# Gated attention in a four-head block: values as the stationary operand, outputs with value columns on partitions, the norm's factor applied behind the projection

## The chip, the cores and the metric

The kernel runs on one core of one Trainium2 chip. The metric is the device time of one execution in microseconds (us). Engines are named as in the profile: PE (TensorE matmuls), PEld (its weight loads), DVE (VectorE), ACT (ScalarE), POOL (GpSimd), SP (SyncE, which issues the large DMAs).

## What is computed

Two blocks run one after the other on 512 tokens of 1024 columns: a block with three branches, and a block of depth 2 whose first layer is an S5 layer beside a convolution. The second layer of the latter, the gated linear attention of four heads (256 key columns and 512 value columns each), is what changes. The reference, cut to it:

```python
g = log_sigmoid(lr @ w_gate_up + b_gate) / 16                 # per key column
# o_t = q_t S_t,  S_t = diag(exp(g_t)) S_{t-1} + k_t^T v_t    (per head, causal)
o = gla_chunked(heads(q) * 256 ** -0.5, heads(k), heads(v), heads(g))
o = rms_norm(o, norm_g)           # per token and head, over the 512 value columns
y = (o.reshape(512, 2048) * silu(r)) @ od_w_out
x = x + rms_norm(y, norm_post[1])
```

The kernel writes the recurrence as masked scores times values: with tokens in four tiles of 128, output tile t is the sum over tiles s ≤ t of scores(s, t) times values(s), ten products of tiles per head. The norm divides a token's 512 outputs by one number, so this number may also be applied after the linear projection.

## The kernel before

Precision: nearly every large product is made of three, with both operands split into a high part (written as fp32r) and the rest (also fp32r): high·high, high·low, low·high. A product of the two halves is one matmul instruction of up to 512 moving columns. A few products (scores, transposes) use plain fp32; there each matmul call of scores is two instructions on PE, and a transpose is one. Weights come in chunks of two 128-row blocks by 512 columns into a ring of four slots (`WR`); ACT writes the high part (`WH`, L1013), DVE the rest (`WL`, L1562), and PE multiplies (L2402, inside `unit`; L2699 for the last projection).

Order: each engine's instructions stand in the program as the code writes them, and semaphores tie them. There is no scheduler. The code of one head is `head(h, last, first)`, once per engine. Head 0 stands by itself, heads 1 and 2 are a loop, head 3 (`last`) stands by itself and differs. PE's work of one head, in order, with its banks (A and B are four PSUM banks of 512 columns each):

1. Values into A, gates into B, values again, the silu gate's input R into B (`unit`, 512-column products of the projected weights).
2. Scores: within a tile into A[2] (L2734, fp32) and its off-diagonal corner into A[3] (L2738), then the six pairs of different tiles (L2764): pairs 0 to 3 into A[1], pairs 4 and 5 into B[3].
3. ACT and DVE turn the scores into high and low parts: `ATS`, `ATSH`, `ATSL` for the four diagonal tiles, `XSH`, `XSL` for the pairs.
4. In heads 0 to 2, PE first does chunk 0 of the next head's queries and keys into B. Then `attend(t)` (L2744) for t = 0 to 3: the stationary operand is a 128x128 tile of scores, the moving operand 512 columns of values, the output has tokens on partitions and value columns along them. That is 10 tile products, each of three instructions.
5. Norm: ACT squares each output tile with a running sum (L1461) and takes the root, DVE takes the reciprocal and writes the normed tile `ON`. PE transposes it, 16 transposes of 128x128 (L2804, in the last head L2774 in four parts between other work), so that value columns are on partitions. DVE multiplies by the silu gate `RR` (L2269, last head L2234), ACT and DVE split the product into `OH` and `OL`.
6. The remaining query and key chunks, then the projection through 512 rows of `od_w_out`, whose result DVE adds into `YO2` (L2282). In the last head `out_tile` (L2699) does the projection by token tile t and half u, and behind it stands the end of the kernel: `last_add` (L2295), weighing, squares on ACT, the final norm (L2309) and the output.

The tile t = 0 part of `attend` needs only the diagonal scores (`ats_lo`), the pairs' low parts are waited for by `xs_lo`.

Of the kernel before, what the change touches and what calls it, by code (L numbers as in the profile page):

```python
# [14 lines left out]
F32 = mybir.dt.float32  # L15
F32R = mybir.dt.float32r
U32 = mybir.dt.uint32
ALU = mybir.AluOpType
# [170 lines left out]
HSEQ_ACT, HSEQ_DVE = 6, 12  # L189

TILE_PAIRS = [(0, 1), (0, 2), (1, 2), (0, 3), (1, 3), (2, 3)]
# [37 lines left out]
def three_branch_s5_gla_kernel(nc, a, out):  # L229
    ctx = ExitStack()  # L230
    with ctx:
# [119 lines left out]
        KD1 = put("KD1", "R4", [2, TT, CHUNK], skip=8192)  # L351
        XSH = put("XSH", "R4", [6, P], F32R, skip=12288)
# [17 lines left out]
        XSL = put("XSL", "YH", [6, P], F32R, skip=8192)  # L370
        ATSH = put("ATSH", "YH", [TT, P], F32R, skip=12288)
        ATSL = put("ATSL", "YH", [TT, P], F32R, skip=14336)
# [3 lines left out]
        ON = put("ON", "YL", [TT, HV], skip=8192)  # L376
        KX = put("KX", "YL", [2, SEQ], skip=8192)
# [3 lines left out]
        def bank(name, m):  # L381
# [48 lines left out]
        lr_out, g_out, sc_out, xs_out, o_out, ot_out = (sem(n) for n in (  # L430
            "lr_out", "g_out", "sc_out", "xs_out", "o_out", "ot_out"))
        qk_copied, v_copied, r_copied = (sem(n) for n in (
            "qk_copied", "v_copied", "r_copied"))
        g_read, ats_copied, on_done, y2_add = (sem(n) for n in (
            "g_read", "ats_copied", "on_done", "y2_add"))
# [57 lines left out]
        def pair_scores(i):  # L493

            return A[1][:, i * P:(i + 1) * P] if i < 4 else B[3][:, (i - 4) * P:(i - 3) * P]

        pair_groups = ((A[1][:, :], slice(0, 4)), (B[3][:, 0:2 * P], slice(4, 6)))
# [249 lines left out]
        def _(pool):  # L747
# [208 lines left out]
            seq.inc(pool.memset(GU[:, :], 0.0))  # L956
            seq.wait()
# [13 lines left out]
        def _(act):  # L971
# [429 lines left out]
            def head(h, last, first=False):  # L1401
# [52 lines left out]
                act.activation(ATSH[:, :, :], ATS[:, :, :], ACT.Copy).then_inc(ats_hi, 1)  # L1454
                for i, (scores, pairs) in enumerate(pair_groups):
                    act.wait_ge(xs_out, h * 2 + (i + 1))
                    act.activation(XSH[:, pairs, :].rearrange("p s i -> p (s i)"), scores, ACT.Copy).then_inc(xs_hi, 1)

                def square(m):
                    act.wait_ge(o_out, h * 4 + (m + 1))  # L1460
                    act.activation(KE[:, m - 2, :] if last and m > 1 else junk[m], A[m], ACT.Square, accum_out=STAT[:, 0, m:m + 1]).then_inc(o_sq, 1)  # L1461

                def out_hi(which):
                    act.wait_ge(o_f, h * 4 + (which + 1))
                    part = tile_of(OH3, which), tile_of(RR, which)
                    if not last:
                        part = OH[:, which, :], RR[:, which, :]
                    act.activation(part[0], part[1], ACT.Copy).then_inc(o_hi, 1)

                if last:  # L1470
                    hsplit(n, QK_AT + 3, 1, loaded(h, QK_AT, last))

                    def norm(t):
                        square(t)
                        act.wait_ge(o_sq, h * 4 + (t + 1))
                        act.activation(STAT[:, 1, t:t + 1], STAT[:, 0, t:t + 1], ACT.Sqrt, scale=1.0 / HV,
                                       bias=EPS[:, 0:1]).then_inc(o_std, 1)
# [9 lines left out]
                hsplit(n, QK_AT + 3, 1, loaded(h, QK_AT, last))  # L1487
                for m in range(4):
                    square(m)
                act.wait_ge(o_sq, h * 4 + 4)  # L1490
                act.activation(STAT[:, 1, :], STAT[:, 0, :], ACT.Sqrt, scale=1.0 / HV, bias=EPS[:, 0:1]).then_inc(o_std, 1)
                hsplit(n, out_at(last), 2, loaded(h, out_at(last)))
                for m in range(4):
                    out_hi(m)
                if not last:
                    qk_out(n + 12, B)
                    hsplit(n, out_at(last) + 2, 2, loaded(h, out_at(last)))
# [22 lines left out]
        def _(dve):  # L1520
# [628 lines left out]

            def head(h, last, first=False):  # L2150
# [67 lines left out]
                dve.tensor_tensor(ATSL[:, :, :], ATS[:, :, :], ATSH[:, :, :].bitcast(F32), ALU.subtract).then_inc(ats_lo, 1)  # L2218
                for i, (scores, pairs) in enumerate(pair_groups):
                    dve.wait_ge(xs_hi, h * 2 + (i + 1))  # L2220
                    dve.tensor_tensor(XSL[:, pairs, :].rearrange("p s i -> p (s i)"), scores,
                                      XSH[:, pairs, :].rearrange("p s i -> p (s i)").bitcast(F32), ALU.subtract).then_inc(xs_lo, 1)
                for m in range(4):
                    scale_rr(m)
                if last:
                    def norm(t):
                        dve.wait_ge(o_std, h + t + 1)
                        seq.inc(dve.reciprocal(STAT[:, 3, t:t + 1], STAT[:, 1, t:t + 1]))
# [34 lines left out]
                if not last:  # L2263
                    hsplit(n, out_at(last), 2)
# [573 lines left out]
```

## Time and profile before

| | us |
|---|---|
| median of 3 runs (lowest, highest) | 1625.76 (1625.61, 1626.21) |
| profiled execution, its own time | 1627.62 |
| its span | 1625.9 |
| PE busy | 1609.1 (99%) |
| PEld busy | 1345.2 (83%) |
| DVE busy | 949.1 (58%) |
| ACT busy | 669.5 (41%) |

The page's second section gives 9 tenths or more for PE in 39 of 40 slices and 8 in the last, and the granted PE clock at 9 tenths or more (full) in all of them. The busy time of one matmul in the trace (about 390 ns for 512 columns) overlaps with the next, so the pace is read from the starts of neighbours, or from a stretch of the chain divided by its instructions. The same holds for DVE and ACT, whose instructions overlap by some 0.1 us.

### The profile page before, as it was taken

To read this page: it belongs to the slowest core of one execution; us is meant where nothing else is said; L and a number is where in the kernel's file an instruction comes from. 1 tells how busy PE (TensorE), PEld (TensorE's weight loads), DVE (VectorE), ACT (ScalarE), POOL (GpSimd) and SP (SyncE) were. 2 spreads that over 40 slices of the span, in tenths; PEclk is the share of its full clock that TensorE was granted. 3 is DMA by queue.
4 is the path that set the end of the run, shared out by engine and by line. 5 is a ranking of instruction groups with operands and counts; after the bars stand their busy time and mean duration, and the time that the engine had idled before them with its cause. 6 is when DMAs were issued, how large, how long until landed. Compare 5 with 4: busy or idle time off the path is not lost.

```text
span 1625.9 us, 19730 instructions
## 1 busy us (share of the span) xinstructions
PE 1609.1 (99%) x7746; PEld 1345.2 (83%) x7746; DVE 949.1 (58%) x1327; ACT 669.5 (41%) x941; POOL 203.9 (13%) x235
## 2 busy tenths in 40 slices
PE   9999999999999999999999999999999999999998
PEld 7888888888888888887898889887888888888887
DVE  4267274662235433456899999984474445454457
ACT  5333342253221223335454554568255435353254
POOL 4990000000000000002322221122000000000000
PEclk9999999999999999999999999999999999999999
DMA  8664643223433333233978987598423233222221
GB/s 254 170 171 134 164 118 95 79 85 117 145 102 92 103 91 95 100 96 105 293 163 212 190 193 201 118 209 212 149 66 93 71 98 92 61 70 90 82 74 65
DMA packets 152535, 207.92 MB, mean 128 GB/s; under 512 B 52303, under 2 KB 75523, under 8 KB 151811
## 3 DMA queue, kind: packets, MB, share of 16 engines
q1 hardware_dynamic: 133219, 174.74, 34.7%
q0 software_dynamic: 17568, 29.89, 11.0%
q10 hardware_dynamic: 1664, 2.13, 0.5%
q8 instruction: 57, 0.93, 0.2%
q14 instruction: 27, 0.22, 0.0%
HBM read 192.05 MB, written 14.68 MB: 127 GB/s over the span
## 4 chain that ended last, share of the span: by engine, by line
PE 80%; DVE 11%; DMA 4%; SPq 2%; ACT 2%; issue 1%; DVEq 0%; ACTq 0%
PE PS L2402 67%; PE PS L2380 3%; DVE TMP L1975 2%; SPq L591 2%; PE PS L2744 2%; DMA WR<-in_ev_w_in_dram 1%; PE PS L2472 1%; PE PS L2699 1%; DVE S L1957 1%; DVE SEGV L1912 1%; DVE FIX L1952 1%; DVE S L1917 1%; PE PS L2612 1%; DVE SEGV L1914 1%; DMA WL<-in_conv_w_pw_dram 1%
## 5 line engine op out<-in xcount | busy, mean ns | idle before, releaser
L2402 PE MATMUL PS<-HH,WH 128*128 128x512 f32 x1216 | 474.6, 390 | 2.1 <-DVE HL L1555 0.9
L2402 PE MATMUL PS<-HH,WL 128*128 128x512 f32 x1216 | 473.3, 389 | 0.0
L2402 PE MATMUL PS<-HL,WH 128*128 128x512 f32 x1216 | 473.1, 389 | 0.0
L987 ACT ACTIVATE WH<-WR 128x1024 fp32r<-128x1024 f32 x200 | 211.8, 1060 | 601.3 <-PE PS L2402 560.1
L1531 DVE TENSOR_TENSOR WL<-WR,WH 128x1024 fp32r<-128x1024 f32 x144 | 181.8, 1269 | 393.3 <-ACT WH L987 392.6
L2402 PEld LDWEIGHTS PS<-HH,WH 128*128 128x128 f32 x1216 | 228.3, 188 | 51.5 <-issue 3.6
L2402 PEld LDWEIGHTS PS<-HH,WL 128*128 128x128 f32 x1216 | 228.2, 188 | 47.5
L2402 PEld LDWEIGHTS PS<-HL,WH 128*128 128x128 f32 x1216 | 228.3, 188 | 47.1
L1975 DVE SCALAR_TENSOR_TENSOR TMP<-CP,PRM,TMP 128x512 f32<-128x512 f32 x232 | 155.2, 743 | 0.0
L2402 PE MATMUL PS<-WH,HH 128*128 128x512 f32 x320 | 126.9, 397 | 0.1
L2402 PE MATMUL PS<-YH,WH 128*128 128x512 f32 x320 | 125.0, 391 | 1.6 <-DMA WL<-in_conv_w_pw_dram 1.1
L2402 PE MATMUL PS<-WL,HH 128*128 128x512 f32 x320 | 125.1, 391 | 0.0
L2402 PE MATMUL PS<-WH,HL 128*128 128x512 f32 x320 | 125.1, 391 | 0.0
L2402 PE MATMUL PS<-YH,WL 128*128 128x512 f32 x320 | 124.5, 389 | 0.0
L2402 PE MATMUL PS<-YL,WH 128*128 128x512 f32 x320 | 124.5, 389 | 0.0
L1562 DVE TENSOR_TENSOR WL<-WR,WH 128x1024 fp32r<-128x1024 f32 x64 | 76.3, 1220 | 55.9 <-ACT WH L1013 55.8
L1013 ACT ACTIVATE WH<-WR 128x1024 fp32r<-128x1024 f32 x64 | 66.3, 1057 | 90.0 <-PE PS L2402 88.8
L2402 PEld LDWEIGHTS PS<-WH,HH 128*128 128x128 f32 x320 | 67.9, 212 | 13.4 <-issue 3.0
L2402 PEld LDWEIGHTS PS<-WH,HL 128*128 128x128 f32 x320 | 67.9, 212 | 10.5 <-issue 0.7
L2402 PEld LDWEIGHTS PS<-WL,HH 128*128 128x128 f32 x320 | 67.9, 212 | 10.1
L2402 PEld LDWEIGHTS PS<-YH,WH 128*128 128x128 f32 x320 | 60.1, 188 | 15.6 <-DVE YA L2007 1.7
L2402 PEld LDWEIGHTS PS<-YH,WL 128*128 128x128 f32 x320 | 60.1, 188 | 12.4
(385 smaller groups left out, 2086.8 us busy)
## 6 DMA issues: line engine op xcount, KB each, us to landing
WR<-in_w_in_dram SPq DMA_DIRECT2D x96, 512.0 KB, 3.7
WR<-in_od_w_in_dram SPq DMA_DIRECT2D x32, 512.0 KB, 3.9
WR<-in_ev_w_in_dram SPq DMA_DIRECT2D x24, 512.0 KB, 5.3
WL<-in_ev_w_in_dram POOLq DMA_DIRECT2D x24, 512.0 KB, 7.9
WR<-in_ev_w_in_dram SPq DMA_DIRECT2D x32, 256.0 KB, 3.3
WR<-in_ev_w_out_dram SPq DMA_DIRECT2D x16, 512.0 KB, 5.5
WR<-in_od_w_in_dram SPq DMA_DIRECT2D x32, 256.0 KB, 3.5
WR<-in_od_w_out_dram SPq DMA_DIRECT2D x16, 512.0 KB, 3.8
```

The source lines that it names most:

```text
L591: sp.dma_start(m[rows, :, cols], TMP[rows, 0, 0:64].unsqueeze(1).to_broadcast([64, PAIRS, 64])).then_inc(zeros_out, 16)
L987: act.activation(WH[:, n % RING, :, :], WR[:, n % RING, :, :], ACT.Copy).then_inc(w_hi, 1)
L1013: act.activation(WH[:, j % RING, :, :], WR[:, j % RING, :, :], ACT.Copy).then_inc(w_hi, 1)
L1531: dve.tensor_tensor(WL[:, s, :, :], WR[:, s, :, :], WH[:, s, :, :].bitcast(F32), ALU.subtract).then_inc(w_lo, SUM_TO - SUM_FROM + 1 if n = ...
L1562: dve.tensor_tensor(WL[:, s, :, :], WR[:, s, :, :], WH[:, s, :, :].bitcast(F32), ALU.subtract).then_inc(w_lo, 1)
L1912: first = seq.inc(dve.tensor_tensor(w1, LAM[:, 0:1, :].unsqueeze(3).to_broadcast(shape), now, ALU.mult))
L1914: second = seq.inc(dve.tensor_tensor(w2, LAM[:, 1:3, :].unsqueeze(3).to_broadcast(shape), now, ALU.mult))
L1917: third = seq.inc(dve.tensor_tensor(nxt, nxt, w1, ALU.add))
L1975: o = dve.scalar_tensor_tensor(CP[:, kt, CPAD:] if last else TMP[:, s, :], CP[:, kt, k:k + SEQ], w, TMP[:, s, :], ALU.mult, ALU.add)
L2380: mm = pe.matmul(out_banks[m], tok(acts(kt)[ai], m), (WH, WL)[wi][:, q, kk, :], start=(kt == 0 and i == 0), stop=(kt == KT - 1 and i == 2))
L2402: mm = pe.matmul(out_banks[m], st, mv, start=(kt == 0 and i == 0), stop=(kt == 2 * per - 1 and i == 2))
L2744: mm = pe.matmul(out, weights[wi], moving[ai], start=start and i == 0, stop=stop and i == 2, skip_group_check=True)
```

## The change

The product in `attend` is turned round. The stationary operand is now a 128x128 tile of values (128 value columns of token tile s), the moving operand the scores of tile s with every later tile, lying side by side in one row of blocks: `SH` and `SL` hold 13 blocks of 128 columns, diagonal and pairs together. For s = 0, 1, 2, 3 the moving operand has 512, 384, 256 and 128 columns. The output A[m] has value columns (block m) on partitions and all 512 tokens along them. The order of `TILE_PAIRS` is by s, and the pairs now go to B[2] and B[3], in three copies instead of two.

The transposes, `ON` and the norm ahead of them are gone. DVE multiplies A[m] by the silu gate at once (`gated`), ACT squares A[m] without a running sum, DVE adds the four squared blocks (`add_squares`, `sum_squares`, three additions), and four fp32 matmuls of 8 columns against a column of ones (`square_sums`, L2748 in the changed kernel) sum over partitions. ACT takes the root, DVE the reciprocal (`out_rstd`), and the factor is applied in the sum behind the projection: `tensor_tensor` becomes `scalar_tensor_tensor` with `STAT[:, 3, t]`.

The diff, cut to its core; its pieces are the buffers, then ScalarE (last head), VectorE, and TensorE (the last piece of it for heads 0 to 2):

```diff
-        XSH = put("XSH", "R4", [6, P], F32R, skip=12288)
+        SH = put("SH", "R4", [BLOCKS, P], F32R, skip=8192)
+        SL = put("SL", "YL", [BLOCKS, P], F32R, skip=4096)
...
-        pair_groups = ((A[1][:, :], slice(0, 4)), (B[3][:, 0:2 * P], slice(4, 6)))
+        pair_groups = ((0, B[2][:, 0:3 * P], slice(1, 4)), (1, B[3][:, 0:2 * P], slice(5, 7)), (1, B[3][:, 2 * P:3 * P], slice(9, 10)))
+        diagonal = slice(0, BLOCKS, 4)
...
-                    norm(0)
-                    norm(1)
-                    out_hi(0)
-                    norm(2)
-                    norm(3)
-                    for t in range(1, TT):
-                        out_hi(t)
+                    for m in range(4):
+                        out_hi(m)
+                        square(m)
+                    out_std(A[3])
                     return
...
+                hsplit(n, QK_AT + 3, 1)
+                def gated(m):
+                    dve.wait_ge(o_out, h * 4 + (m + 1))
+                    dve.tensor_tensor(RR[:, m, :], A[m], RR[:, m, :], ALU.mult).then_inc(o_f, 1)
+                def add_squares(m):
+                    dve.wait_ge(o_sq, h * 4 + (m + 2))
+                    return seq.inc(dve.tensor_tensor(junk[m], junk[m], junk[m + 1], ALU.add))
+                def sum_squares():
+                    seq.wait(add_squares(2))
+                    dve.tensor_tensor(junk[0], junk[0], junk[2], ALU.add).then_inc(sq_sum, 1)
...
-                        dve.tensor_tensor(YO2[:, t, u * NC:(u + 1) * NC], (A, B)[u][t], YO2[:, t, u * NC:(u + 1) * NC],
-                                          ALU.add).then_inc(y2_add, 1)
+                        dve.scalar_tensor_tensor(YO2[:, t, u * NC:(u + 1) * NC], (A, B)[u][t], STAT[:, 3, t:t + 1],
+                                                 YO2[:, t, u * NC:(u + 1) * NC], ALU.mult, ALU.add).then_inc(y2_add, 1)
...
-                def attend(t):
-                    mm = product(A[t], (ATSH[:, t, :], ATSL[:, t, :]), (V2[:, t, :], V2L[:, t, :]), True, t == 0)
-                    for s in range(t):
-                        i = TILE_PAIRS.index((s, t))
-                        if i == 4:
-                            pe.wait_ge(xs_lo, h * 2 + 2)
-                        mm = product(A[t], (XSH[:, i, :], XSL[:, i, :]), (V2[:, s, :], V2L[:, s, :]), False, s == t - 1)
+                def attend(m):
+                    for s in range(TT):
+                        for i, (wi, ai) in enumerate(halves):
+                            scores = (SH, SL)[ai][:, 4 * s:3 * s + TT, :].rearrange("p b i -> p (b i)")
+                            mm = pe.matmul(A[m][:, s * P:SEQ], (V2, V2L)[wi][:, s, m * P:(m + 1) * P], scores,
+                                           start=(s == 0 and i == 0), stop=(s == TT - 1 and i == 2), skip_group_check=True)
                     mm.then_inc(o_out, 1)
+                def square_sums(out):
+                    pe.wait_ge(sq_sum, h + 1)
+                    for t in range(TT):
+                        mm = pe.matmul(out[:, 8 * t:8 * t + 8], ET[:, 0, t * P:(t + 1) * P], ONEC[:, :], start=True, stop=True)
+                    mm.then_inc(sm_out, 1)
...
+                for m in range(4):
+                    attend(m)
+                unit(n + QK_AT, B, H, nowait, False, chunks=(1, 2))
+                pe.wait_ge(o_f, h * 4 + 1)
+                square_sums(A[0])
+                unit(n + QK_AT, B, H, nowait, False, chunks=(3,))
```

TensorE in the last head, from the last pair of scores on, before. `KX` and `QX` are keys and queries, `V_148` and `V2L` the high and low parts of the values:

```order
L2764 MATMUL PS<-QX,KX 128x128 x2
L2744 MATMUL PS<-V_148,ATSH 128x512 [waits ats_lo]
L2744 MATMUL PS<-V2L,ATSH 128x512
L2744 MATMUL PS<-V_148,ATSL 128x512
L2744 MATMUL PS<-V_148,ATSH 128x512 [waits xs_lo]
L2744 MATMUL PS<-V2L,ATSH 128x512
L2744 MATMUL PS<-V_148,ATSL 128x512
L2744 MATMUL PS<-V_148,XSH 128x512
```

The same place in the changed kernel (`V_149` is the high part of the values there):

```order
L2757 MATMUL PS<-QX,KX 128x128 x2
L2740 MATMUL PS<-SH,V_149 128x512 [waits xs_lo,ats_lo]
L2740 MATMUL PS<-SL,V_149 128x512
L2740 MATMUL PS<-SH,V2L 128x512
L2740 MATMUL PS<-SH,V_149 128x384
L2740 MATMUL PS<-SL,V_149 128x384
L2740 MATMUL PS<-SH,V2L 128x384
L2740 MATMUL PS<-SH,V_149 128x256
L2740 MATMUL PS<-SL,V_149 128x256
L2740 MATMUL PS<-SH,V2L 128x256
L2740 MATMUL PS<-SH,V_149 128x128
```

The first product waited for the diagonal scores alone (`ats_lo`) and a later one for a group of pairs; now the first waits for the last group of pairs too. No other work of PE stands between the scores and this wait in the last head, before or now. One output tile was 3 to 12 instructions of 512 columns, and is now always 12, of four widths.

VectorE in the last head, from the last scale of the silu gate to the third low part, before (`ON` is the normed output, `RR` the gated one, `OL_160` its low part):

```order
L2208 TENSOR_SCALAR RR<-RR,PRM 128x512 [waits r_copied] x4
L2228 RECIPROCAL STAT<-STAT 128x1 [waits o_std]
L2230 TENSOR_SCALAR ON<-PS,STAT 128x512 [waits dve_seq]
L2234 TENSOR_TENSOR RR<-PS,RR 128x4x128 [waits ot_out,rr_in]
L2228 RECIPROCAL STAT<-STAT 128x1 [waits o_std]
L2230 TENSOR_SCALAR ON<-PS,STAT 128x512 [waits dve_seq]
L2238 TENSOR_TENSOR OL_160<-RR,OH_159 128x4x128 [waits o_hi]
L1562 TENSOR_TENSOR WL<-WR,WH 128x1024 [waits w_hi]
L2234 TENSOR_TENSOR RR<-PS,RR 128x4x128 [waits ot_out]
L2228 RECIPROCAL STAT<-STAT 128x1 [waits o_std]
```

And in the changed kernel:

```order
L2201 TENSOR_SCALAR RR<-RR,PRM 128x512 [waits r_copied] x4
L1553 TENSOR_TENSOR WL<-WR,WH 128x1024 [waits w_hi]
L2222 TENSOR_TENSOR RR<-PS,RR 128x512 [waits o_out,rr_in]
L2227 TENSOR_TENSOR OL_161<-RR,OH_160 128x512 [waits o_hi]
L2222 TENSOR_TENSOR RR<-PS,RR 128x512 [waits o_out]
L2231 TENSOR_TENSOR ET<-ET 128x512 [waits o_sq]
L2227 TENSOR_TENSOR OL_161<-RR,OH_160 128x512 [waits o_hi]
L2222 TENSOR_TENSOR RR<-PS,RR 128x512 [waits o_out]
L2227 TENSOR_TENSOR OL_161<-RR,OH_160 128x512 [waits o_hi]
```

The split of a weight chunk (`WL`) and one addition of squares (`ET`) stand ahead of or between the gated tiles, the reciprocals and `ON` are gone.

TensorE in the last head at the first tokens of the projection, where it used to begin after two parts of the transposes; before:

```order
L2774 MATMUL PS<-ident,ON 128x128 x3
L2699 MATMUL PS<-WH,OH_159 128x512 [waits w_lo,o_lo]
L2699 MATMUL PS<-WH,OL_160 128x512
L2699 MATMUL PS<-WL,OH_159 128x512
L2699 MATMUL PS<-WH,OH_159 128x512
```

In the changed kernel the projection of these tokens is in two parts: value blocks 0 to 2 for both halves, then block 3. Its beginning:

```order
L2691 MATMUL PS<-WH,OH_160 128x512 [waits w_lo,o_lo]
L2691 MATMUL PS<-WH,OL_161 128x512
L2691 MATMUL PS<-WL,OH_160 128x512
L2691 MATMUL PS<-WH,OH_160 128x512
L2691 MATMUL PS<-WH,OL_161 128x512
```

The end of this part, with block 3 of the two halves and the sums of squares:

```order
L2691 MATMUL PS<-WH,OH_160 128x512 [waits o_lo]
L2691 MATMUL PS<-WH,OL_161 128x512
L2691 MATMUL PS<-WL,OH_160 128x512
L2691 MATMUL PS<-WH,OH_160 128x512 [waits o_sq,o_lo]
L2691 MATMUL PS<-WH,OL_161 128x512
L2691 MATMUL PS<-WL,OH_160 128x512
L2748 MATMUL PS<-ONEC,ET 128x8 [waits sq_sum,o_f]
L2748 MATMUL PS<-ONEC,ET 128x8 x3
L2691 MATMUL PS<-WH,OH_160 128x512
```

The first instruction waited for the low part of the first tile (`o_lo` counted 1) and now for that of the third block (`o_lo` counted 3).

## Rows read from the trace of the kernel before

**Rows 1.** The page, section 1: busy time, share of the span and instructions of each engine.

```profile
PE 1609.1 (99%) x7746; PEld 1345.2 (83%) x7746; DVE 949.1 (58%) x1327; ACT 669.5 (41%) x941; POOL 203.9 (13%) x235
```

**Rows 2.** Busy time by stretch: stretch, length, busy time (instructions) by engine, granted clock, DMA.

```profile
1300.00:1400.00 100.00, 100.00 (x472) 82.57 (x470) 48.12 (x73) 41.88 (x60) 0.00 (x0) 1.00 0.27 84
...
1600.00:1626.00 26.00, 19.96 (x93) 16.30 (x90) 19.47 (x30) 9.02 (x26) 0.00 (x0) 0.94 0.20 81
```

**Rows 3.** Chain that ended last, from 1260 us: start, length, engine, line, instructions.

```profile
1388.95 6.95 PE PS L2744 x30
...
1401.39 1.75 PE PS L2804 x16
1403.13 38.09 PE PS L2402 x168
...
1600.88 19.10 PE PS L2699 x84
```

**Rows 4.** TensorE's weight loads by line and shape: busy us, mean ns.

```profile
L2764 PEld LDWEIGHTS PS<-QX,KX 128*128 128x128 f32 x96 | 11.0, 192 | 0.3
...
L2744 PEld LDWEIGHTS PS<-V2L,XSH 128*128 128x128 f32 x24 | 4.5, 188 | 1.0
...
L2738 PEld LDWEIGHTS PS<-QD,KD 128*64 128x64 f32 x64 | 4.0, 138 | 0.5
```

**Rows 5.** TensorE in order of time, second head: start, length, line, count.

```profile
1379.44 1.15 PE L2738 MATMUL PS<-QD,KD 128*64 128x64 f32 x16
1380.52 2.94 PE L2764 MATMUL PS<-QX,KX 128*128 128x128 f32 x24
1383.22 0.47 PE L2402 MATMUL PS<-HH,WH 128*128 128x512 f32 x1
1383.53 0.39 PE L2402 MATMUL PS<-HL,WH 128*128 128x512 f32 x1
```

**Rows 6.** ScalarE in order of time, second head.

```profile
1377.77 2.07 ACT L1450 ACTIVATE RR<-PS 128x512 f32<-128x512 f32 x4 [4.38 <-PE PS L2402]
```

**Rows 7.** TensorE in order of time, last head.

```profile
1589.18 0.50 PE L2744 MATMUL PS<-V,ATSH 128*128 128x512 f32 x1
1589.52 0.40 PE L2744 MATMUL PS<-V2L,ATSH 128*128 128x512 f32 x1
...
1596.43 0.39 PE L2744 MATMUL PS<-V,XSL 128*128 128x512 f32 x1
```

**Rows 8.** ScalarE in order of time, last head.

```profile
1588.37 0.60 ACT L1457 ACTIVATE XSH<-PS 128x512 fp32r<-128x512 f32 x1
1589.26 0.38 ACT L1457 ACTIVATE XSH<-PS 128x256 fp32r<-128x256 f32 x1 [0.30 <-PE PS L2764]
1589.54 1.05 ACT L1013 ACTIVATE WH<-WR 128x1024 fp32r<-128x1024 f32 x1
...
1594.88 0.63 ACT L1468 ACTIVATE OH<-RR 128x512 fp32r<-128x512 f32 x1 [2.30 <-DVE RR L2234]
...
1596.86 0.60 ACT L1461 ACTIVATE KE<-PS 128x512 f32<-128x512 f32 x1 [0.44 <-PE PS L2744]
```

**Rows 9.** VectorE in order of time, last head.

```profile
1588.43 0.69 DVE L2218 TENSOR_TENSOR ATSL<-ATS,ATSH 128x512 fp32r<-128x512 f32 x1 [0.70 <-ACT ATSH L1454]
1589.04 1.07 DVE L2221 TENSOR_TENSOR XSL<-PS,XSH 128x512 fp32r<-128x512 f32 x2
1590.02 1.67 DVE L2208 TENSOR_SCALAR RR<-RR,PRM 128x512 f32<-128x512 f32 x4
...
1596.22 1.22 DVE L1562 TENSOR_TENSOR WL<-WR,WH 128x1024 fp32r<-128x1024 f32 x1
...
1600.48 1.29 DVE L2234 TENSOR_TENSOR RR<-PS,RR 128x512 f32<-128x512 f32 x2
...
1603.08 0.69 DVE L2295 TENSOR_TENSOR YO<-PS,YO 128x512 f32<-128x512 f32 x1
...
1607.69 0.68 DVE L2295 TENSOR_TENSOR YO<-PS,YO 128x512 f32<-128x512 f32 x1
```

More of the change, by code:

```diff
@@ L1463, in out_hi @@
[L1463 to L1468, printed above, removed]
-                if last:
[L1471 to L1477, printed above, removed]
-                    norm(0)
-                    norm(1)
-                    out_hi(0)
-                    norm(2)
-                    norm(3)
-                    for t in range(1, TT):
-                        out_hi(t)
+                act.activation(SH[:, diagonal, :], ATS[:, :, :], ACT.Copy).then_inc(ats_hi, 1)
@@ new lines, in head, with out_hi @@
+                for group, scores, blocks in pair_groups:
+                    act.wait_ge(xs_out, h * 2 + (group + 1))
+                    act.activation(SH[:, blocks, :].rearrange("p s i -> p (s i)"), scores, ACT.Copy).then_inc(xs_hi, 1)
+                hsplit(n, QK_AT + 3, 1, loaded(h, QK_AT, last))
+                def square(m):
+                    act.wait_ge(o_f, h * 4 + (m + 1))
+                    act.activation(junk[m], A[m], ACT.Square).then_inc(o_sq, 1)
+                def out_hi(m):
+                    act.wait_ge(o_f, h * 4 + (m + 1))
+                    act.activation((OH3 if last else OH)[:, m, :], RR[:, m, :], ACT.Copy).then_inc(o_hi, 1)
@@ L2217, in head @@
                 dve.wait_ge(ats_hi, h + 1)
[L2218 to L2222, printed above, removed]
+                dve.tensor_tensor(SL[:, diagonal, :], ATS[:, :, :], SH[:, diagonal, :].bitcast(F32), ALU.subtract).then_inc(ats_lo, 1)
@@ L2253, in head @@
+                if last:
                     out_lo(3)
+                sum_squares()
+                if last:
+                    out_rstd()
                     dve.wait_ge(y2_zero, 1)
@@ L2691, in _, with out_tile @@
             mm.then_inc(lr_out, 1)
-            def out_tile(n0, acts, t, u):
-                for kt in range(4):
+            def out_tile(n0, acts, t, u, kts=range(4)):
+                for kt in kts:
                     if t == 0 and kt % 2 == 0:
@@ L2801, in head @@
-                pe.wait_ge(on_done, h * 4 + 4)
-                for m in range(4):
-                    for t in range(TT):
-                        mm = pe.transpose(A[m][:, t * P:(t + 1) * P], ON[:, t, m * P:(m + 1) * P], ident[:, :])
-                    mm.then_inc(ot_out, 1)
-                if not last:
-                    unit(n + QK_AT, B, H, nowait, False, chunks=(2, 3))
+                unit(n + QK_AT, B, H, nowait, False, chunks=(0,),
+                     bank_ready=lambda m: pe.wait_ge(xs_lo, h * 3 + (1 if m == 2 else 3)) if m >= 2 else None)
```

169 lines of the change are left out of this document (69 added, 100 removed).

## The prediction

> **What bounds the kernel now.** I read the page first: PE is busy for 1609.1 of 1625.9 us [rows 1]. Busy time alone doesn't say that PE sets the end everywhere, so the busy time by stretch came next: in the attention heads PE is busy for all of 100 us, while DVE and ACT are near 45, and the granted clock is 1.00 (the 2.4 GHz level); only the last 26 us have some 6 us without PE [rows 2]. The chain of waits confirms it: from 1260 to 1620 us it stays on PE, only what stands behind PE's last product follows [rows 3]. So in heads 0 to 2 time is saved or lost by PE's instructions alone, as long as no new wait appears; in the last head the waits count too, as the tail behind it starts with PE's last product. Then I looked up the paces: the weight loads by shape [rows 4] and the order of time on PE, ACT and DVE around the scores and the values product [rows 5 to 9].
>
> **Removed on PE.** 16 transposes per head, 1.75 us with the change of type around them [rows 3]. Four heads: 7.0 us. The last head has them in four parts at the same price.
>
> **The values product.** Before: 30 instructions of 512 columns in 6.95 us, 0.2317 each [rows 3]. After: 48 instructions with the same number of columns (12 each of 512, 384, 256 and 128: 15360, as 30 x 512). So nothing changes if time goes by columns, and the 18 further instructions cost what a narrow one has beyond its columns. 512 columns at 2.4 GHz are 213 ns, and the long stretch of 168 takes 38.09/168 = 0.2267 [rows 3], so one instruction has about 13 ns on top. By that 384 columns take 0.1735 and 256 take 0.120. For 128 the same sum would give 0.067, but there the weight load is nearer. The loads of 128 fp32 columns show 192 ns and those of 64 show 138 [rows 4]: 54 ns for 64 columns, so some 107 for 128, the rest being a latency that overlaps. The only pace with 128 weight columns and 128 moving ones is that of the score pairs, plain fp32: (1383.22 - 1380.52)/24 = 0.1125 [rows 5]; 64 columns of both take (1380.52 - 1379.44)/16 = 0.0675 [rows 5]. No fp32r product narrower than 512 is in this trace. Bounds for it at 128: 0.067 below, and above two instructions of the pairs' kind, 0.225, as if a narrow fp32r product went at the full fp32 pace. I take 0.112, that of the nearest row, whose weight load is of the same size (188 and 192 ns [rows 4]). Per head: 12 x (0.2317 + 0.1735 + 0.120 + 0.112) = 7.65, or +0.70 us.
>
> The Trainium skill, "TensorE: Matmul & The Clock Gate", section "LDWEIGHTS (loading the stationary operand)", puts a load at the number of columns divided by 1.2, in ns: 107 for 128 columns. By that rule, which the difference of the two load lengths agrees with, narrow products gain nothing below 256 columns. The same page, "Back-to-back issue gap", puts a sustained product of 128 columns at 81 ns; the lowest here with 128 columns on both sides is a transpose, 1.75/16 = 0.109 [rows 3]. By this figure the sum below would come out at an estimate of +1.1 us in place of +3.15.
>
> **The sums of squares.** Four fp32 products of 8 columns per head, two instructions each as all fp32 products here but the transposes, so 8 loads of 128 columns. At the pairs' pace 8 x 0.1125 = 0.90, and 0.08 for the change back to fp32r (0.31 instead of 0.23 to the next start [rows 5]): 0.98 us. Lower bound with the 0.0675 of the narrowest row: 0.62.
>
> **Heads 0 to 2.** +0.70 + 0.98 - 1.75 = -0.07 each, -0.2 together. Does PE find new waits there? The pairs now need the banks of R's third and fourth part, whose four silus end at 1377.77 + 2.07 = 1379.84 [rows 6], ahead of the pairs at 1380.52 [rows 5]. The third block of the chunk behind the scores needs the first group's low part, 1.4 us after it starts, and the fourth the last one, 2.1 us after. By the last head's rows, where this runs the same way: the low parts come about 0.4 and 1.3 us after the last pair (worked out below). So both are hidden, by 0.8 us or more. The three additions, the root and the sum over partitions lie beside 48 query and key products (10.9 us), and `scalar_tensor_tensor` in place of `tensor_tensor` lies beside DVE's spare half [rows 2]. Cost zero; if the cover failed, the order of it would be 0.5 us per head.
>
> **The last head, first wait.** Before, the values product starts at 1589.18 and its second instruction at 1589.52 [rows 7], straight behind the pairs. Now it waits for the low part of the last pair, with nothing to do in between. ACT's copy of 256 columns starts at 1589.26 and gives way at 1589.54 [rows 8]; a third copy of 128 is 0.28 more: 1589.82. DVE then has two low parts: 512 columns are 0.61 from start to start and 256 are 0.37 (1590.02 - 1589.04 less 0.61) [rows 9], 128 then 0.26: 1590.47. With the load of the first weights, PE starts at 1590.6, 1.4 later; the 0.1 for the change of type goes into it. Then 7.65 us: the product ends at 1598.25.
>
> **The last head, second wait.** DVE comes out of the low parts at 1590.47, has the four scales of the silu gate (1.6 us) and the split of a weight chunk (1.2) [rows 9], which is moved ahead of the gating: 1593.2. The first output block is there at 1592.7 (0.43 from the last product's start to its reader [rows 7, 8]), so DVE's own queue sets the start. From here it is a relay: gating 0.69 and copy 0.63, ACT's square 0.5 behind it, DVE's next instruction 0.6 after the last [rows 8, 9]. Gating 0 at 1593.2, its high part done 1594.55, low part 0 until 1595.2, gating 1, copy and square until 1597.05, the addition of squares that stands here on DVE until 1597.7, low part 1 until 1598.3, gating 2 and its copy until 1599.65, low part 2 until 1600.4. PE's projection needs low part 2 before its first instruction: 1600.5, 2.25 us after its product ended. Queued behind this wait is everything that is left of PE, and the end of the kernel with it. Then 24 instructions (5.46), the squares (0.98; their sum is done by 1603.7, so no wait), and 72 more at 19.10/84 = 0.2274 [rows 3], 16.37: PE ends at 1623.3, where it ended at 1600.88 + 19.10 = 1619.98 [rows 3]. **+3.35 us.** The transposes are already out of this.
>
> **The tail.** The factor is ready only after the squares, about 1607.7, so DVE starts its additions 4.6 us later than before (1603.08). A token tile takes DVE 4.6 us (1607.69 - 1603.08 [rows 9]) and PE 5.45, so DVE catches up: after three tiles it is at 1621.6, does the first half of the fourth until 1623.0, and the second is there at 1623.6. Reserve about half a microsecond, then the tail is as before.
>
> **Sum.** -0.2 + 3.35 = +3.15 us. The profiled execution of before took 1627.62, its span 1625.9 with 1.7 around it; it would become 1630.8. The median is 1.86 below that execution: 1625.76 + 3.15 = **1628.9 us**. What a measurement can tell from no change is about 0.2%, 3.25 us, so this forecast sits just at that line. Its own range, with 0.7 for the last head's relay and 0.2 per head for the narrow products, is 1627.4 to 1630.4.
>
> **Rivals.**
>
> 1. *Narrow fp32r products go at the fp32 pace.* At 128 columns 0.225 instead of 0.112: +1.35 per head. The last head takes only some 0.2 of it, as the relay there has slack against the product. 3 x (2.05 + 0.98 - 1.75) + 3.55 = +7.4: 1633.2. For it: every narrow product in the trace is plain fp32. Against it: nothing in the rows ties the pace to the width. 22%.
>
> 2. *Not slower: narrow products go by their columns, loads are hidden.* 0.067 at 128 columns (+0.16 per head with the 512-column ones) and 0.62 for the squares: 3 x (0.16 + 0.62 - 1.75) = -2.9, and the last head +3.0, since the relay and not the product ends second there. About 0.1: 1625.9. It decides from the point at which two loads of 128 fp32 columns can follow in less than about 0.09 us. For it: the load of the next weights may begin while the product runs, as the 83% busy PEld shows [rows 1]. Against it: the difference of load lengths [rows 4]. 18%; 1626.9 with the figure of 81 ns would fall in here too.
>
> 3. *A new wait in the loop.* If ACT's and DVE's three groups come more than 0.8 us later than worked out, PE stalls inside the chunk behind the scores, by up to 1 us in three heads: 3 us on top of the forecast, 1631.9. The margins speak against it. 5%.
>
> 4. *Clearly faster.* Case 2 together with both waits of the last head gone: 3 x -0.97 and -0.97, 1621.9. It would need DVE's order to be other than it is. 5%.
>
> The rest, 50%, is the forecast, and its error splits at the line: half of it slower by over 0.2%, half within. Slower 0.25 + 0.22 + 0.05 = 0.52, within 0.25 + 0.18 = 0.43, faster 0.05. Range for all: 1625.3 (case 2 with a little) to 1633.8 (case 1).
>
> **What would show it.** On the profile of the changed kernel: starts of neighbours in the 128-column products 0.11 apart (0.07 or 0.22 for rivals 2 and 1); the values product 7.65 us in the chain; eight instructions of squares in 0.9 us; PE without idle time in heads 0 to 2; in the last head about 1.4 us idle before the values product, with DVE's low part as the releaser, and 2.2 before the first projection product; PE's last product at 1623. The forecast is wrong if PE idles elsewhere, or if DVE doesn't catch up in the tail.

## The result, and the profile after

| | before | changed |
|---|---|---|
| median, us (first measurement, 8 runs each) | 1626.26 | 1630.01 |
| lowest, highest | 1625.61, 1627.74 | 1628.76, 1632.13 |
| ratio of the changed kernel to before (95% interval) | | 1.0023 (1.0015 to 1.0032) |
| profiled execution, span | 1627.62, 1625.9 | 1630.45, 1628.7 |
| PE busy | 1609.1 | 1610.9 |

The change makes the kernel slower by 3.75 us, 0.23%. A second measurement of the same kernel gave 1.0022 (1.0013 to 1.0031). The forecast was 1628.9, slower by 3.15, with a range of its own from 1627.4 to 1630.4.

The chain of waits of the changed kernel (columns as in [rows 3]), second head first, then the last head:

```profile
1375.82 1.78 PE PS L2727 x16
...
1387.04 7.61 PE PS L2740 x48
...
1405.61 0.79 PE PS L2748 x8
...
1478.59 1.78 PE PS L2727 x16
...
1581.35 1.78 PE PS L2727 x16
...
1588.33 1.58 DVE RR L2201 x4
1589.91 0.70 DVE WL L1553
...
1590.96 0.69 DVE RR L2222
...
1596.74 0.64 ACT OH L1467
...
1597.41 0.70 DVE OL L2227
...
1598.15 7.31 PE PS L2691 x24
1605.47 0.79 PE PS L2748 x8
1606.26 16.50 PE PS L2691 x72
...
1622.78 0.76 DVE YO L2287
```

In the heads of the loop the chain is on PE throughout. The values product is 7.61 us where it was 6.95, the sums of squares are 0.79 where the transposes were 1.75 [rows 3]. From one head's scores to the next it is 1478.59 - 1375.82 = 102.77; before it was 102.88. In the last head the chain leaves PE at the end of the scores, runs through the relay of DVE and ACT and comes back at 1598.15.

PE in order of time, last head (columns as in [rows 5]; in brackets the idle time before and who ended it):

```profile
1588.47 0.47 PE L2740 MATMUL PS<-SH,V 128*128 128x512 f32 x1 [1.39 <-DVE SL L2214]
1588.78 0.39 PE L2740 MATMUL PS<-SL,V 128*128 128x512 f32 x1
...
1590.11 0.22 PE L2740 MATMUL PS<-SH,V 128*128 128x128 f32 x1
1590.16 0.28 PE L2740 MATMUL PS<-SL,V 128*128 128x128 f32 x1
1590.28 0.27 PE L2740 MATMUL PS<-SH,V2L 128*128 128x128 f32 x1
1590.39 0.45 PE L2740 MATMUL PS<-SH,V 128*128 128x512 f32 x1
...
1598.15 0.79 PE L2691 MATMUL PS<-WH,OH 128*128 128x512 f32 x1 [1.92 <-DVE OL L2227]
1598.74 0.63 PE L2691 MATMUL PS<-WH,OL 128*128 128x512 f32 x1
1599.17 0.63 PE L2691 MATMUL PS<-WL,OH 128*128 128x512 f32 x1
...
1601.30 0.51 PE L2691 MATMUL PS<-WH,OL 128*128 128x512 f32 x1
1601.65 0.39 PE L2691 MATMUL PS<-WL,OH 128*128 128x512 f32 x1
1601.88 0.39 PE L2691 MATMUL PS<-WH,OH 128*128 128x512 f32 x1
```

Two waits of 1.39 and 1.92 us are there, where [rows 7] show the product right behind the scores, and where the projection used to follow four transposes without a wait. The first product of 128 columns is followed after 0.05 us; from then on 0.12 and 0.11 lie between the starts. Behind the second wait the first 512-column product is followed after 0.59 us and the next six after 0.43 each, then 0.35, and from there it is 0.23 again. In the trace of before the clock is lower only in the stretch with the end of the kernel (0.94 [rows 2]), and there it falls at about 1623 us, behind PE's last product, where no product is left that it could lengthen. The busy time by stretch (columns as in [rows 2]) names it:

```profile
1300.00:1400.00 100.00, 100.00 (x489) 83.61 (x488) 47.30 (x72) 41.03 (x57) 0.00 (x0) 1.00 0.27 85
1590.00:1597.00 7.00, 6.23 (x42) 5.70 (x40) 4.83 (x7) 2.49 (x5) 0.00 (x0) 1.00 0.00 0
1597.00:1604.00 7.00, 5.85 (x19) 4.71 (x20) 3.28 (x5) 1.97 (x4) 0.00 (x0) 0.76 0.00 0
1604.00:1622.00 18.00, 18.00 (x85) 15.02 (x84) 13.78 (x21) 6.50 (x20) 0.00 (x0) 1.00 0.16 65
```

The mean granted clock in the stretch from 1597 to 1604 us is 0.76: a part of it at the lower of the two levels (1.2 GHz), behind 1.92 us without work. The low part is that of the slow starts: the mean is 1.00 from 1596 to 1598 us and 0.50 from 1598.15 to 1601.30. The first 24 projection products take 7.31 us instead of the 5.46 expected.

### The profile page after: what moved, and what is told of

Its sections match the earlier page's. It is cut to its first block, busy times and chain, and to the rows that moved or that the text cites. A ratio compares the mean times of both kernels' runs of the same rounds, so it can differ in the third digit from the quotient of the medians.

```text
span 1628.7 us, 19812 instructions
## 1 busy us (share of the span) xinstructions
PE 1610.9 (99%) x7786; PEld 1350.3 (83%) x7786; DVE 950.1 (58%) x1324; ACT 665.7 (41%) x926; POOL 205.3 (13%) x236
## 4 chain that ended last, share of the span: by engine, by line
PE 85%; DVE 11%; ACT 2%; DMA 1%; issue 1%; SPq 0%; DVEq 0%; ACTq 0%
PE PS L2394 72%; PE PS L2372 3%; DVE TMP L1966 2%; PE PS L2691 1%; PE PS L2740 1%; PE PS L2464 1%; DVE S L1948 1%; DVE SEGV L1903 1%; DVE FIX L1943 1%; DVE S L1908 1%; PE PS L2604 1%; DVE SEGV L1905 1%; DMA WL<-in_conv_w_pw_dram 1%; PE PS L2757 1%; PE PS L2571 1%
## 5 line engine op out<-in xcount | busy, mean ns | idle before, releaser
L1522 DVE TENSOR_TENSOR WL<-WR,WH 128x1024 fp32r<-128x1024 f32 x144 | 190.1, 1326 | 390.6 <-ACT WH L988 390.1
L1553 DVE TENSOR_TENSOR WL<-WR,WH 128x1024 fp32r<-128x1024 f32 x64 | 76.3, 1219 | 52.6 <-ACT WH L1014 52.5
```

The lines of the kernel that those rows point to most:

```text
L1522: dve.tensor_tensor(WL[:, s, :, :], WR[:, s, :, :], WH[:, s, :, :].bitcast(F32), ALU.subtract).then_inc(w_lo, SUM_TO - SUM_FROM + 1 if n = ...
L1553: dve.tensor_tensor(WL[:, s, :, :], WR[:, s, :, :], WH[:, s, :, :].bitcast(F32), ALU.subtract).then_inc(w_lo, 1)
```

## The experiments

The theory after the result: the three earlier heads gain a little, and the last head loses the rest through its two waits, of which the second, set by the relay on DVE and ACT, costs its own length and in some executions a low clock behind it. Rivals: the loss lies in the narrow products of all heads; or the waits are covered by the tail; or the first measurement was chance in the transfers ahead of the heads. The measure that tells these apart is the length of the last head in the profiled execution, from the first score product to the end of PE's last product, which all that comes ahead of the head leaves alone: 36.65 us before (1583.33 to 1619.98), 41.56 in the changed kernel (1581.19 to 1622.75).

### The projection begins earlier

```diff
-                    first_kts, last_kt = range(3), [3]
-                    for kts in (first_kts, last_kt):
+                    for kts in ((0, 1), (2,), (3,)):
```

The three groups are value blocks of the projection of the first tokens.

> The changed kernel, but the last head's projection begins when value blocks 0 and 1 are split, not 0 to 2. Theory (the second wait of the last head costs 2.1 us and, in executions in which the granted clock falls to its lower level behind it, another 1.8 us for the first products): PE begins within 0.3 us of the end of the values product, no low clock behind it, PE's last product ends 3.8 us earlier than in the changed kernel, ratio to the kernel before near 1.000 (+0.3 us). Rival (the loss lies in the three earlier heads or in the narrow products, the last head's waits are paid for by something that is late anyway, such as VectorE's additions in the tail): at most 0.5 us gained, ratio stays at 1.002.

Measured: 1627.58 us, ratio 1.0005 (0.9996 to 1.0014). The chain in the last head:

```profile
1588.41 0.63 DVE SL L2214 x2
...
1589.18 7.77 PE PS L2740 x48
1596.95 5.66 PE PS L2691 x24
1602.61 0.79 PE PS L2748 x8
1603.40 16.48 PE PS L2691 x72
```

No wait between the values product and the projection, 24 products in 5.66, the last head in 37.99 us: 3.57 less than changed. The larger part of the loss of 4.91 is the second wait with its clock.

### The first wait split

```diff
-                    pe.wait_ge(xs_lo, h * 3 + 3)
+                    pe.wait_ge(xs_lo, h * 3 + 1)
...
                     for s in range(TT):
+                        if wait_between and s == 1:
+                            pe.wait_ge(xs_lo, h * 3 + 3)
...
-                        attend(m)
+                        attend(m, m == 0)
```

> The changed kernel, but in the last head the values product's first three instructions (512 columns of scores of token tile 0) wait for the first group of pairs only, the later ones for the last group. Theory: the first wait falls from 1.4 to 0.5 us, but the relay on VectorE and ScalarE behind it (its start set by VectorE's scales and weight split, not by PE) stays where it is, so the second wait grows by what the first loses; the end moves by less than 0.3 us, ratio 1.002 to 1.003. Rival (PE's own position sets the end, the waits add up): 0.7 us faster.

Measured: 1631.01 us, ratio 1.0023 (1.0014 to 1.0032). PE:

```profile
1587.38 0.47 PE L2742 MATMUL PS<-SH,V 128*128 128x512 f32 x1 [0.52 <-DVE SL L2214]
...
1597.93 0.80 PE L2691 MATMUL PS<-WH,OH 128*128 128x512 f32 x1 [2.60 <-DVE OL L2227]
```

The first wait fell from 1.39 to 0.52, the second rose to 2.60, the last head is 41.55 us long, as before this edit (41.56). The relay sets the time, and PE's own position ahead of it doesn't. The 0.87 us that the first wait lost are worth nothing here. By the medians this kernel is even somewhat slower than the changed one: 4.43 us above the kernel before in its own measurement, where the changed kernel is 3.75 and 3.38 above. Its profile shows the low clock too (0.50 from 1598 to 1600 us), behind the longer wait. That this comes in more of its executions than in the changed kernel's would fit, but isn't shown.

### The second wait filled with work

```diff
+                    for i in range(9):
+                        pe.matmul(B[3], (V2, V2L)[i % 2][:, 0, 0:P], SH[:, 0:4, :].rearrange("p b i -> p (b i)"), start=True, stop=True)
```

> The changed kernel with nine more fp32r products of 512 columns (2.05 us) behind the values product of the last head, into a bank that is free, so PE works through the second wait instead of idling. They change no result. Theory (the idle time of PE, not the wait's length, brings the clock down): the products behind start at the same moment (within 0.2 us) at 0.23 us each instead of 0.43, PE ends 1.5 to 1.8 us earlier in the profiled execution and the granted clock of all runs shows 0.999; median 0.5 to 1.8 us below the changed kernel's, as only some executions of it have the low clock. Rival (the low clock comes from what the product itself draws, or from the narrow products ahead): the slow start stays, the time is the changed kernel's.

Measured: 1629.96 us, ratio 1.0018 (1.0009 to 1.0027). Chain, and PE's busy time by stretch (the clock is behind the busy time):

```profile
1595.66 2.15 PE PS L2769 x9
1597.81 5.50 PE PS L2691 x24
1603.31 0.79 PE PS L2748 x8
```

```profile
1597.00:1604.00 7.00, 7.00 (x37) 1.00 0.00 0
```

With PE at work through the wait the clock stays at 1.00, and the same 24 products take 5.50 us instead of 7.31. They start within 0.25 us of the same point of the head (17.21 and 16.96 us after its first score product), and the last head is 40.00 us long, 1.56 less than in the changed kernel. So it is the missing work ahead, and not the products themselves or the narrow ones, that brings the clock down. In time the expected gain hardly shows: the median is 3.38 us above the kernel before, where the changed kernel's are 3.75 and 3.38 above, and by the means it is 2.96 against 3.83 and 3.65, with intervals that overlap. The long runs are gone: the longest is 1630.47, against 1632.13.

How often the low clock comes in the changed kernel stays open. In that kernel, six of 19 runs (both measurements) lie between 1630.45 and 1632.13 with a mean clock of 0.997 or 0.998, mean 1631.4; the other 13, at 0.999, have a mean of 1629.4. That would fit a low clock in about a third of the executions. But the mean clock of a run doesn't tell where it was low: it is 0.998 in 30 of 93 runs of the kernel before in the later measurements, and those are 1.1 us longer than the others; it is 0.998 in three of the 11 runs of the filled kernel, where 0.999 was expected of all; and "all three edits" below has 0.998 in its profiled execution, with the low clock only behind PE's last product. By the means the share is about a half, an estimate from 3.83 and 3.65 us over the kernel before, between the 3.00 that the heads add up to without the low clock (3.35 for the last, as in the filled kernel, less 0.35 for the three others) and 4.56 with it. And in the profiles the low clock is there each time that PE stood idle for 1.91 us or more ahead of the projection: in both of the changed kernel, with the wait split, and with the squares in fp32r (below), whose profiled execution of 1629.09 us is no long one.

### Are narrow products bound by their weight load?

```diff
+                            if s == TT - 1:
+                                scores = (SH, SL)[ai][:, 8:10, :].rearrange("p b i -> p (b i)")
-                            mm = pe.matmul(A[m][:, s * P:SEQ], ...
+                            mm = pe.matmul(A[m][:, min(s, TT - 2) * P:SEQ], ...
```

> The changed kernel, but the narrowest products (128 columns, 48 in all four heads) run over 256 columns: a wrong block of scores is added to two token tiles, so the output isn't the reference's. Theory (below 256 columns the load of the next 128x128 fp32 weights sets the pace, 0.115 us): each costs the 0.120 of 256 columns, the values product of a head goes from 7.61 to 7.7 us, +0.1 us in three heads, at most +0.4 in all. Rival (time goes by columns with a fixed addition): 48 x 0.053 = +2.5 us in all, 0.64 a head. Other rival (narrow fp32r products run at the full fp32 pace): a clear gain.

Measured: 1629.93 us, ratio 1.0018 (1.0009 to 1.0027). One head's values product, from the chain, and the first 24 projection products of the last head:

```profile
1283.75 7.70 PE PS L2742 x48
...
1597.80 5.74 PE PS L2691 x24
```

7.70 instead of 7.61: twice the columns in 12 of the 48 instructions of a head cost 0.09 us, not 0.64. Below 256 columns the pace doesn't go by columns, and the narrow products are not slower than that either. Rivals 1 and 2 of the prediction fall.

The Trainium skill's "TensorE: Matmul & The Clock Gate", section "LDWEIGHTS (loading the stationary operand)", gives 107 ns for 128 columns of weights by its rule, and the trace agrees, at 0.11 to 0.12 us from start to start. The figure of 81 ns for a sustained product of 128 columns, on the same page of the Trainium skill in "Back-to-back issue gap", is not what these fp32r products show: behind the first of three they follow at 0.12 and 0.11 us, and the measurement decides.

In this kernel's profile the low clock didn't appear behind a second wait of 1.77 us; its last head is 40.00 us. The projection begins at the same point of the head as in the changed kernel (16.97 and 16.96 us) and its first 24 products take 5.74 us, so 1.57 of the 7.31 is the low clock.

### The addition of squares behind the last low part

```diff
                 gated(1)
-                add_squares(0)
                 if last:
                     out_lo(1)
+                else:
+                    add_squares(0)
...
                 if last:
                     out_lo(3)
+                    add_squares(0)
                 sum_squares()
```

> The changed kernel, but in the last head VectorE's first addition of squares stands behind the last low part instead of between gating 1 and low part 1. Theory (the relay of VectorE and ScalarE sets when the projection begins, and this addition, with its wait for ScalarE's second square, costs it about 1.1 us): low part 2 is done 1.0 us earlier, the second wait is 1.0 instead of 2.0 us, and the low clock behind it is gone or rarer; 1.0 to 2.5 us faster than the changed kernel (1630.0). Rival (low part 2 waits for the product's third block): no gain.

Measured: 1628.34 us, ratio 1.0013 (1.0003 to 1.0022), 1.3 to 1.7 less than the changed kernel (1.92 above the kernel before in its own measurement, where that is 3.75 and 3.38 above). PE:

```profile
1587.93 0.47 PE L2742 MATMUL PS<-SH,V 128*128 128x512 f32 x1 [1.39 <-DVE SL L2214]
...
1596.52 0.50 PE L2693 MATMUL PS<-WH,OH 128*128 128x512 f32 x1 [0.76 <-DVE OL L2227]
```

One addition, which nobody needed at this point, held up the relay: it waits 1.19 us for a square and takes 0.6 itself, where low part 1 alone would wait 0.70 for its high part. That is 1.09 us, and by as much PE's projection begins earlier in the head (15.87 instead of 16.96 us). In the changed kernel the addition stands in VectorE's rows so:

```profile
1592.95 0.68 DVE L2222 TENSOR_TENSOR RR<-PS,RR 128x512 f32<-128x512 f32 x1
1594.82 0.69 DVE L2231 TENSOR_TENSOR ET<-ET 128x512 f32<-128x512 f32 x1 [1.19 <-ACT ET L1463]
1595.42 0.69 DVE L2227 TENSOR_TENSOR OL<-RR,OH 128x512 fp32r<-128x512 f32 x1
1596.03 0.68 DVE L2222 TENSOR_TENSOR RR<-PS,RR 128x512 f32<-128x512 f32 x1
1597.41 0.69 DVE L2227 TENSOR_TENSOR OL<-RR,OH 128x512 fp32r<-128x512 f32 x1 [0.70 <-ACT OH L1467]
```

Without it the second wait is 0.76 us, the clock stays up, and the last head is 38.90 us.

### Both waits shortened, then all three edits

> The projection begins at value blocks 0 and 1, and the first scores of the values product wait for the first group only. Theory: the values product ends 0.85 us earlier than with the early begin alone, but the relay delivers low part 1 at the same time as there, where PE had only 0.15 us to spare, so a wait of 0.7 us comes back ahead of the projection: within 0.3 us of the early begin alone (ratio 1.0003 to 1.0005). Rival (waits add up): 0.85 us better.

Measured: 1627.44 us, ratio 1.0005 (0.9996 to 1.0014), last head 38.05 us. PE:

```profile
1587.74 0.47 PE L2742 MATMUL PS<-SH,V 128*128 128x512 f32 x1 [0.51 <-DVE SL L2214]
...
1596.32 0.50 PE L2691 MATMUL PS<-WH,OH 128*128 128x512 f32 x1 [0.68 <-DVE OL L2227]
```

As expected, a wait of 0.68 us comes back; the early begin alone was 37.99.

> Early begin, split wait and late addition together. Theory: now the relay is 1.1 us earlier and the 0.85 us of the first wait are gained: no wait ahead of the projection, PE's last product 0.8 us earlier than with the early begin alone, 4.4 us earlier than in the changed kernel; ratio 0.9997 to 1.0002. Rival (the late addition delays the sum of squares, and the products of ones wait for it): the gain is lost again at those, as an idle time of PE behind the first 24 products.

Measured: 1626.96 us, ratio 1.0001 (0.9992 to 1.0010), last head 37.43 us. PE has one wait of 0.51 us left ahead of the product, none behind it, but:

```profile
1601.60 0.39 PE L2693 MATMUL PS<-WL,OH 128*128 128x512 f32 x1
1602.07 1.03 PE L2752 MATMUL PS<-ONEC,ET 128*128 128x8 f32 x8
```

The products of ones start 0.47 instead of 0.23 us after their neighbour; the 1.03 in the chain, instead of 0.79, is the same 0.24 us. So 0.56 of the 0.8 us are gained, and the rival is right for the rest: the sum of squares is late now.

### The sums over partitions in fp32r

```diff
-        ONEC = put("ONEC", "R6", [8], skip=7168)
+        ONEC = put("ONEC", "R6", [8], F32R, skip=7168)
+        ETR = put("ETR", "R1", [SEQ], F32R, skip=12288)
...
-                    dve.tensor_tensor(junk[0], junk[0], junk[2], ALU.add).then_inc(sq_sum, 1)
+                    dve.tensor_tensor(ETR[:, :], junk[0], junk[2], ALU.add).then_inc(sq_sum, 1)
...
-                        mm = pe.matmul(out[:, 8 * t:8 * t + 8], ET[:, 0, t * P:(t + 1) * P], ONEC[:, :], start=True, stop=True)
+                        mm = pe.matmul(out[:, 8 * t:8 * t + 8], ETR[:, t * P:(t + 1) * P], ONEC[:, :], start=True, stop=True)
```

With all three edits:

> As all_three, and the sums over partitions in all four heads are fp32r products: VectorE's last addition rounds the squares, four instructions in place of eight. Theory (an instruction of 8 columns costs the load of its 128x128 weights, 0.107 us): 0.79 becomes about 0.4 us per head, 1.5 us in all, ratio near 0.9990. Rival (the pace of such products is another in fp32r, or the change of type costs as much): less than 0.5 us.

Measured: 1625.55 us, ratio 0.9992 (0.9983 to 1.0001). And alone in the changed kernel:

> The changed kernel with the sums over partitions as four fp32r instructions of 8 columns instead of eight fp32 ones. Theory (each costs the load of its weights, 0.107 us, as the difference of one instruction in the chain shows): 0.45 us per head, 1.8 us in all, whatever the waits of the last head do: PE's product behind the squares starts 0.45 earlier in every head. Rival (in the last head the wait and the low clock swallow it): gain in three heads only.

Measured: 1629.11 us, ratio 1.0017 (1.0007 to 1.0026). The chain of the latter, second and last head:

```profile
1404.80 0.34 PE PS L2749 x4
1405.14 32.81 PE PS L2395 x144
...
1603.79 0.34 PE PS L2749 x4
```

0.34 for four instructions where eight were 0.79, in every head: the four that are gone took 0.11 each, with nearly no columns. That is the size of a weight load once more, and the gain is there in the last head too, which is 41.15 us long instead of 41.56. In time the kernel is only 0.53 us below the changed kernel by the medians of one measurement (0.8 by the means) instead of the 1.8 expected, with intervals that overlap; how often each had the low clock isn't known. Here too the profile shows it, behind a second wait of 1.91 us: the first 24 products take 7.34. With the other three edits the last head is 36.95 us long, and the median is the lowest of all, 0.9 us below the kernel before in the same measurement, but the interval reaches just beyond 1: a gain that is likely, not shown.

### The result again, and the first wait alone in the kernel before

> The changed kernel once more, unaltered, on the chip of this call. Theory (last head +4.9 us where the low clock comes behind the second wait, +3.1 where it doesn't, three heads -0.12 each): ratio 1.0018 to 1.0030, and the runs spread over more than 2 us, those with the lower mean clock being the longer ones. Rival (the loss of the first measurement was in part chance of the transfers ahead of the heads): below 1.0015.

Measured: 1629.64 us, ratio 1.0022 (1.0013 to 1.0031). The rival falls: the loss comes back on another occasion. Its profile shows the same last head: waits of 1.39 and 1.91 us, 7.35 for the first 24 products, 41.61 us in all.

In the kernel before:

```diff
                     pe.wait_ge(ats_lo, h + 1)
+                    pe.wait_ge(xs_lo, h * 2 + 2)
                     attend(0)
-                    pe.wait_ge(xs_lo, h * 2 + 1)
```

> The kernel before, with the first wait of the change alone: in the last head the values product starts only when the last group of pairs is split. Theory (nothing in the last head of before makes up for a later PE): about 1.2 us idle ahead of the product, PE ends 1.0 to 1.2 us later in the last head, ratio 1.0005 to 1.0008. Rival (the parts of the transposes wait for VectorE anyway, so the lost time is found again there): less than 0.4 us.

Measured: 1627.65 us, ratio 1.0007 (0.9998 to 1.0016), inconclusive by time, clear in the trace:

```profile
1589.87 0.47 PE L2744 MATMUL PS<-V,ATSH 128*128 128x512 f32 x1 [1.02 <-DVE XSL L2221]
```

The last head is 37.71 us long (1582.95 to 1620.66), 1.06 more than before. The same wait that is worth nothing ahead of the relay of the changed kernel costs its whole length where PE has work ready behind it.

## Why the prediction was right, and where not

*Heads 0 to 2*: forecast -0.07 each, measured 102.77 against 102.88 to 102.91 from scores to scores, -0.11 to -0.14. The values product was put at 7.65 and took 7.61, with the narrow instruction priced from the nearest row. The squares were put at 0.98 in the chain's terms and took 0.79; a part of that comes back as a longer piece of the products around them, so the head gained less than the single terms say (+0.66 + 0.79 - 1.75 = -0.30). No new wait appeared, as forecast.

*First wait*: forecast 1.4, measured 1.39.

*Second wait*: forecast 2.25 ahead of PE's first instruction, measured 1.92 as idle time, and 2.1 from the product's last start plus its pace (1595.96 + 0.11) to 1598.15. The relay ran as the rows of before had let expect: low part 2 at 1600.4 on the clock of before, which is 1598.3 in the profile after, as its last head starts 2.14 us earlier; it was there at 1598.1.

*The tail*: VectorE started its additions at 1606.80, 25.6 us into the head where it was 19.75 before, so 5.9 later instead of the 4.6 forecast (1.6 of it by the clock), and it caught up; its last addition waited 0.47 us for PE, as before (0.82). Here the forecast of half a microsecond to spare held.

*The step that failed* is "Then 24 instructions (5.46)": it took the pace of a busy PE for products that stand behind an idle stretch. They took 7.31 in the profiled execution, 1.85 more: 1.57 by a granted clock partly on the lower level, and 0.28 because behind a wait they take 5.74 even at the full clock (with the narrow products widened; 5.73 with the late addition). The prediction had no term for either, and none of its rivals held the low clock. With it the last head lost 4.91 us and not 3.35.

Without the low clock the last head is 40.00 long (with the wait filled, and with the narrow products widened), 3.35 more than before, which is the forecast to the digit. That is in part luck: the product (7.61 for 7.65), the second wait (2.1 for 2.25) and the squares (0.79 for 0.98) were put too high by 0.4 together, and the first 24 products and the 72 behind them (16.50 for 16.37) too low by as much. For the median it was +3.15 against +3.75 and +3.38: the three heads gained a little more than forecast, and the low clock came on top in a part of the executions.

*Rivals*: case 1 (fp32 pace) is excluded by the 0.12 and 0.11 us between the starts, case 2 (time by columns) by the widened products; case 3 by the loop heads' chain, which is all PE; case 4 by the two waits, which are both there. It would have needed another order on VectorE, and a changed order on PE and VectorE does bring back 4.1 us of the last head's 4.9 (41.56 to 37.43) before the squares are touched.

The profiled executions differ by only 2.8 us in span although the last head alone lost 4.91: the changed kernel's reached the first head's scores 1.8 us earlier (1273.05 against 1274.82). That is ahead of all that was changed, and in the traces of the changed kernel's relatives this point lies anywhere from 1272.5 to 1274.0. It is not the change's doing, as the medians come out of the heads alone: by the last head's length against 36.65, less 0.35 for the three others, the early begin should be 0.99 us above the kernel before, both waits shortened 1.05, all three edits 0.43 and the late addition 1.90, and their medians are 1.00, 1.02, 0.54 and 1.92 above it, each in its own measurement.

## What to carry to other kernels

Where one engine is busy all the time, as PE is here, a product that is turned round into narrower instructions is priced with the weight load as the least time of each (0.11 us here at 128 weight columns), and what it gains can be small against a wait that appears where the engine has nothing else to do: look for the last iteration, which lacks the filler of the loop. In a relay between two engines, each instruction that the next hand-over doesn't need belongs behind it; and a wait of PE should be priced with the clock behind it, not only with its own length.

## What the runs showed that was not expected

The granted clock falls to its lower level after a stretch as short as 1.92 us without work on PE, with 7.6 us of uninterrupted products ahead of it and a wait of 1.39 ahead of those, and seven products of 512 columns are then followed by the next only after 0.43 us or more, instead of 0.23. The same came behind 1.91 us (twice) and 2.60 us. It stayed up behind 1.77 us in one profile, behind 0.76 and 0.68 in others, and with the gap filled. Yet at the end of the kernel before, where PE had worked through the last head without a wait, it was still at 1.00 for 3 us after PE's last product (1619.98 to 1623). So the length of the gap alone doesn't tell what follows. A sum of 8-column products costs about as much as its weight loads, some 0.11 us each, in fp32 as in fp32r, but fp32 needs two of them.
